# Expert weights of a hybrid decoder step: the load of the ring from half pieces in seven buffers to pairs in three

## The chip, the cores and the metric

The kernel runs on one NeuronCore of a Trainium2 chip. The metric is device time in microseconds (us): the median of the timed runs, with the kernel before and the changed kernel run on the same chip.

## The reference

One inference step of a two-layer trunk on 256 prompt tokens and 8 single-token samples, width 1024, all in float32. Layer 0 mixes tokens (gated linear attention beside a short convolution) and applies a dense SwiGLU. Layer 1 is an S5 state-space mixer followed by a mixture of experts. Only the last part matters here:

```
logits = xt @ w_router                      # 264 tokens, 8 experts, top 2
for e in range(8):
    he = silu(xt @ w_gate[e]) * (xt @ w_up[e])        # 1024 -> 3584
    y += comb[:, e:e+1] * (he @ w_down[e])            # 3584 -> 1024
```

The weights of the eight experts are 8 x 3 x 1024 x 3584 float32 numbers, 352 MB, and each is read from HBM once.

## The kernel before, in words

Every engine has one instruction stream, written out by hand, with semaphores between them. SyncE (SP) issues the weight loads in program order, TensorE (PE) multiplies, ScalarE (ACT) and VectorE (DVE) split weights into a high and a low part where products need both, and move results.

**Pieces, halves, units.** An expert has 21 pieces (gate, up and down in seven chunks) of 2 MB. A piece is loaded as two *halves* of 1 MB (128 partitions x 8 KB), one DMA each, and used as four *units* of 0.5 MB. All experts together are 336 halves, numbered 0 to 335 here in the order in which they are loaded and used.

**Buffers.** Three ring tiles of 2 MB hold six halves. A seventh half lies in the tile `hT` (`half_ring`, with `HALVES = 7`). Ten spare buffers serve halves 0 to 33 besides. From half 36 on there are only the seven: the load of half *m* waits until half *m - 7* is used up (semaphore `raw_used`, counted in units), and it tells its landing by its buffer's own semaphore (`half_loaded`). The lines are `load` (first full job), `load_first` (halves 0 to 41) and the loop over `m` at line 831 (halves 84 to 335).

**Jobs.** Halves 0 to 41 are the first lot: 64 tokens, raw float32 products (`FIRST_LOT`). Halves 42 to 83 are one full job of 128 tokens, whose weights ACT and DVE split first (L666, L671), six units ahead of PE; there `raw_used` is counted by DVE's split. Halves 84 to 335 are the list `MIX`: five more lots of 64 tokens, and one big expert of 128 + 64 tokens whose 21 pieces are strewn among the lots' pieces.

**A lot's piece** needs 32 matmuls straight from the ring (`hidden_pair`, `down_pair`), each unit counting `raw_used` at its last matmul. **A big piece** first needs the same raw products for 64 tokens over all four units, and then, unit by unit, the split products for 128 tokens (`hidden_lot`, `down_lot`); there a unit counts `raw_used` only at its *first split* matmul. In a chunk of a lot stand gate, the turning of the chunk before (L2988), up and down. The order of `MIX` is 17 lot pieces; then seven groups of three big pieces, with three lot pieces between the big pieces of a group and six between two groups; and ten lot pieces behind the last.

The wait of PE for a half stands in `loaded_unit`, that of ACT in `split_hi` and in its own `mix`. SP's stores of results (`y_rows`) stand in the same stream between the loads. The host lays the weights out so that each half is one contiguous megabyte (`laid_out`).

Of the kernel before, what the change touches and what calls it, by code (L numbers as in the profile page):

```python
# [15 lines left out]
P = 128  # L16
# [13 lines left out]
EXPERTS = 8  # L30
# [7 lines left out]
RING = 3  # L38
# [160 lines left out]
def hybrid_trunk(nc, x_prompt, x_sample, c_prompt, c_sample, state_gla, state_conv, state_s5_re, state_s5_im,  # L199
# [11 lines left out]
    with ExitStack() as ctx:  # L211
# [382 lines left out]

        def ring_place(h):

            return (h - 2 * SPARE) % HALVES

        def loaded_count(j, h):

            return 16 * (NH // HALVES) * j + 16 * ((h - 2 * SPARE) // HALVES + 1)

        SPARE_GROUPS = (0, 0, 0, 1, 1, 1, 2, 2, 3, 3)

        def spare_group(m):

            return SPARE_GROUPS[m % DEEP - 2]
# [13 lines left out]
        def wait_first_half(eng, m):  # L621


            if is_spare(m):
                g = spare_group(m)
                eng.wait_ge(spare_loaded[g], 16 * SPARE_GROUPS.count(g) * (m // DEEP + 1))
            elif m < 2 * DEEP + 2:
                eng.wait_ge(half_loaded[first_place(m)], 16 * ((m if m < 2 else m - SPARE if m < 2 + DEEP else m - 2 * SPARE) // HALVES + 1))
            else:
                eng.wait_ge(half_loaded[ring_place(m)], loaded_count(0, m))  # L630

        UNIT = HALF // 2
        hi_slots, lo_slots = ([w[i // 2][:, UNIT * (i % 2):UNIT * (i % 2) + UNIT] for i in range(6)] for w in (w_hi, w_lo))
# [3 lines left out]
        def unit_count(j, u):  # L637

            return NU * j + DENSE_HALVES + u + 1
# [22 lines left out]
        def split_hi(act, j, s, u):  # L662

            if u % 2 == 0:
                act.wait_ge(half_loaded[ring_place(u // 2)], loaded_count(j, u // 2))
            act.activation(hi_slots[u % AHEAD], raw_unit(u), ACT.Copy).then_inc(hi_ready, 1)  # L666

        def split_lo(dve, s, u, done):
# [62 lines left out]
        def _(sp):  # L731
# [6 lines left out]

            def load(j, h, e):

                sp.wait_ge(raw_used, unit_count(j, 2 * (h - HALVES) + 1))
                sp.dma_start(half_ring[ring_place(h)], expert_rows[bass.ds(e * (NH * P) + P * h, P), :])\
                    .then_inc(half_loaded[ring_place(h)], 16)

            glu_tiles = dense_halves[-1][2]
            spare_free = [[(out_stored, 16 * 9), (y_moved, 2)]]
# [3 lines left out]

            def load_first(h):

                if h >= DEEP:
                    sp.wait_ge(raw_used, unit_count(0, 2 * (h - (DEEP if h < 2 * DEEP + 2 else HALVES)) + 1))
                elif is_spare(h):
                    for what, n in spare_free[h - 2]:
                        sp.wait_ge(what, n)
                elif first_place(h) < 2 * RING:
                    sp.wait_ge(*used[NPIECES - RING + first_place(h) // 2])
                else:  # L760
                    sp.wait_ge(xt_full, 6)
                sp.dma_start(first_buffer(h), expert_rows[P * h:P * h + P, :])\
                    .then_inc(spare_loaded[spare_group(h)] if is_spare(h) else half_loaded[first_place(h) if h < 2 * DEEP + 2 else ring_place(h)], 16)

            def store_lot(rows, src):

# [64 lines left out]
            for m in range(NH * BIG, NH * EXPERTS):  # L831
                item = stream[(m - NH * BIG) // 2]
                name, k, c = item
                sp.wait_ge(raw_used, unit_count(0, 2 * (m - HALVES) + 1))
                h = 2 * kinds.index((name[4:] if k is None else name, c)) + m % 2
                e = big_expert if k is None else lot_experts[k - 1]
                sp.dma_start(half_ring[ring_place(m)], expert_rows[bass.ds(e * (NH * P) + P * h, P), :])\
                    .then_inc(half_loaded[ring_place(m)], 16)
                if m == NH * BIG + HALVES + 3:
                    sp.wait_ge(y_ready, 2 * BIG)  # L840
                    at = FULL_ROW + P * (BIG - 2)
                    sp.dma_start(y_rows[at:at + P, :], y_job.rearrange("q a b -> q (a b)")).then_inc(y_row_stored, 16)
                if m in y_due:
                    item = y_due[m]
                    sp.wait_ge(y_ready, Y_COUNT[item])
                    if item[0] == "big_down":
                        at = FULL_ROW + P * (BIG - 1)
                        sp.dma_start(y_rows[at:at + P, :], y_job.rearrange("q a b -> q (a b)")).then_inc(y_row_stored, 16)
                        store_lot(BIG_ROW, y_b)
                    else:  # L850
                        store_lot(LOT_ROW + LOT * (item[1] - 1), y_lot)
# [327 lines left out]
        def _(act):  # L1179
# [447 lines left out]
            def mix(items):  # L1627

                for item in items:
                    name, k, c = item  # L1630
                    if name in ("big_gate", "big_up", "big_down"):
                        for q in range(4):
                            n, u = UNIT_AT[item] + q, big_unit(item, q)
                            if q % 2 == 0:
                                act.wait_ge(half_loaded[ring_place(n // 2)], loaded_count(0, n // 2))
                            big_slot_free(act, u)
                            act.activation(hi_slots[u % AHEAD], raw_unit(n), ACT.Copy).then_inc(hi_ready, 1)  # L1637
                    if name == "up":
                        act.wait_ge(raw_used, mix_count(item, 3))
                        act.activation(g_act_lot[:, c % 2, :], lot_bank(c)[:, 0:256], ACT.Silu).then_inc(g_ready, 1)  # L1640
                    if name == "big_gate":
                        act.wait_ge(gate_full, NCHK * BIG_SPLIT + c + 1)
                        act.activation(g_act[:, c % 2, :], bank[0][:, :], ACT.Silu)
                        act.activation(g_act_b[:, c % 2, :], bank[1][:, 0:256], ACT.Silu).then_inc(g_ready, 1)
                    if name == "big_turn":
                        act.wait_ge(ht_full, TURN_AT[item])
                        act.activation(h_b[c % 2], bank[1][:, 0:256], ACT.Copy)
                        act.activation(h_t[c % 2][0], bank[0][:, :], ACT.Copy).then_inc(ht_hi_ready, 1)
                    if name == "x_full":
                        for half in range(2):  # L1650
                            xg_hi(0, half, (4, 5))
                    if name == "x":
                        act.wait_ge(lots_turned, k + 3)
                        act.activation(xg_raw.rearrange("q a b -> q (a b)"), bank[6][:, :], ACT.Copy).then_inc(xg_lots_ready, 1)
                    if item in Y_COUNT:
                        if name == "big_down":
                            act.wait_ge(down_done, NCHK * (BIG_SPLIT + 1))
                            act.wait_ge(y_row_stored, 16 * BIG_SPLIT)
                            act.activation(y_b, bank[3][:, :], ACT.Copy)
                            for i in range(2):  # L1660
                                ins = act.activation(y_job[:, i, :], bank[4 + i][:, :], ACT.Copy)
                            ins.then_inc(y_ready, 2)
                        else:
                            act.wait_ge(raw_used, mix_count(item, 3))
                            if k:
                                act.wait_ge(y_lots_stored, LOTS_STORED[item])
                            act.activation(y_lot if k else y_b, bank[7][:, :], ACT.Copy).then_inc(y_ready, 2)
                            if k == 0:
                                for u in range(AHEAD):
                                    split_hi(act, 1, 0, u)  # L1670
# [687 lines left out]
        def _(pe):  # L2358
# [605 lines left out]
            def mix(items):  # L2964

                def loaded_unit(n):

                    if n % 2 == 0:
                        if n < NU:
                            wait_first_half(pe, n // 2)  # L2970
                        else:
                            pe.wait_ge(half_loaded[ring_place(n // 2)], loaded_count(0, n // 2))

                if items is MIX:
                    pe.wait_ge(xg_lo_ready, 2 * BIG_SPLIT + 2)
# [116 lines left out]
def laid_out(inputs):  # L3092
# [6 lines left out]
        blocks.append(np.asarray(inputs[name])[layer][r:r + P * k, c0:c0 + n].reshape(k, P, n).transpose(1, 0, 2).ravel())  # L3099
    out["dense_rows"] = np.concatenate(blocks)  # L3100
    gate, up, down = (np.asarray(inputs[n])[0] for n in ("w_exp_gate", "w_exp_up", "w_exp_down"))
    rows = np.empty((EXPERTS, 2 * EXPERT_PIECES, P, HALF), gate.dtype)
    for m, (kind, c) in enumerate(KINDS):
        if kind == "down":
            piece = down[:, W * c:W * c + W, :].reshape(EXPERTS, 2, 2, P, D)
        else:
            piece = (gate if kind == "gate" else up)[:, :, W * c:W * c + W].reshape(EXPERTS, 2, 4, P, W)
        rows[:, 2 * m:2 * m + 2] = piece.transpose(0, 1, 3, 2, 4).reshape(EXPERTS, 2, P, HALF)
    out["expert_rows"] = rows.reshape(-1, HALF)
    return out  # L3110


# [19 lines left out]
```

## Time and profile before

| | us |
|---|---|
| median of 3 runs | 1525.88 (1524.11 to 1528.27) |
| the profiled execution | 1524.88 |
| its span, first to last instruction | 1523.0 |
| PE busy | 1400.8 (92%) |
| VectorE busy | 649.5 (43%) |
| ScalarE busy | 531.8 (35%) |
| GpSimd busy | 110.0 (7%) |

A *row* of the trace's views is either a stretch of time with the share that each engine was busy, a group of instructions, or one step of the chain of work that ended last, with its start and its length in us. The share of the DMA queues is a mean over the 16 DMA engines of the core; 1.00 means that all of them moved data all the time. GB/s is what they moved. "us to landing" of a DMA is counted from its issue by SP to the semaphore that tells that all of it has landed.

### The profile page before, as it was taken

The page shows a single profiled execution, that of the slowest core. Times are in us where ns is not written, and L with a number is a line of the kernel's source. Part 1 is how long each engine was busy: PE and PEld are TensorE (multiplying, and loading weights), DVE is VectorE, ACT ScalarE, POOL GpSimd, SP SyncE. Part 2 cuts the span into 40 slices and gives each one's busy share as a digit, 9 for nine tenths or more (in the row PEclk, how much of TensorE's full clock was granted, in tenths as well). Part 3 has the DMA queues.
Part 4 walks back from the last instruction along what each step waited for, and adds up shares of the span by engine and source line. Part 5 has one row for each costly group of instructions (what it writes and reads, how often), then busy time and mean ns, then how long its engine had stood idle before and what let it go on. Part 6 is the DMA issues. An engine that isn't in the chain of part 4 may idle for free.

```text
span 1523.0 us, 22700 instructions
## 1 busy us (share of the span) xinstructions
PE 1400.8 (92%) x9466; PEld 998.2 (66%) x9466; DVE 649.5 (43%) x989; ACT 531.8 (35%) x852; POOL 110.0 (7%) x222
## 2 busy tenths in 40 slices
PE   7998979999988989999899988999999999999983
PEld 3786859998867678755588734555465555555541
DVE  2545664466646986420599501223131313122304
ACT  2731454541235666330587401212121212121203
POOL 1005210000001220051000000000000000000001
PEclk9997989999999889999999999999999999999997
DMA  9763479443564426889999999999999999999993
GB/s 380 287 274 116 155 300 387 173 149 134 202 235 194 167 84 243 346 348 423 421 397 395 396 411 421 420 421 421 421 421 421 421 421 422 416 421 416 414 419 144
DMA packets 65084, 497.17 MB, mean 326 GB/s; under 512 B 7536, under 2 KB 7807, under 8 KB 13776
## 3 DMA queue, kind: packets, MB, share of 16 engines
q1 hardware_dynamic: 59202, 473.27, 76.7%
q0 software_dynamic: 5232, 21.20, 3.7%
q8 instruction: 76, 1.25, 0.3%
q10 hardware_dynamic: 542, 1.20, 0.2%
q14 instruction: 32, 0.26, 0.0%
HBM read 477.27 MB, written 18.39 MB: 325 GB/s over the span
## 4 chain that ended last, share of the span: by engine, by line
PE 47%; DMA 12%; DVE 2%; issue 1%; ACT 0%; POOL 0%; SPq 0%; ACTq 0%; DVEq 0%; POOLq 0%
PE bank L2364 45%; DMA ring<-in_expert_rows_dram 11%; DMA hT<-in_expert_rows_dram 1%; PE bank L2988 1%; DVE hT L2183 0%; DMA fT<-y_rows,row_i 0%; DMA y_rows<-arena 0%; DVE arena L2345 0%; PE bank L2930 0%; PE bank L3019 0%; PE bank L2862 0%; PE bank L2809 0%; PE bank L3017 0%; DVE arena L2337 0%; DVE arena L2347 0%
## 5 line engine op out<-in xcount | busy, mean ns | idle before, releaser
L2364 PE MATMUL bank<-ring,fT 128*64 128x256 f32 (+1 forms) x3136 | 431.3, 425 | 28.7 <-DMA ring<-in_expert_rows_dram 25.8
L2364 PEld LDWEIGHTS bank<-ring,fT 128*64 128x64 f32 x3136 | 216.8, 137 | 222.4 <-issue 90.2
L2364 PE MATMUL bank<-parts,w_hi 128*128 128x264 f32 x1600 | 306.5, 293 | 24.3 <-DVE parts L1751 21.6
L2364 PEld LDWEIGHTS bank<-parts,w_hi 128*128 128x128 f32 x1600 | 256.8, 195 | 34.5 <-issue 14.5
L2364 PE MATMUL bank<-parts,w_lo 128*128 128x264 f32 x800 | 231.6, 289 | 0.0
L2364 PE MATMUL bank<-w_hi,parts 128*128 128x512 f32 x672 | 202.8, 397 | 3.3 <-DVE w_lo L671 3.3
L577 DVE TENSOR_TENSOR w_lo<-ring,w_hi 128x2048 fp32r<-128x2048 f32 x50 | 114.9, 2302 | 139.9 <-ACT w_hi L571 139.7
L2364 PEld LDWEIGHTS bank<-parts,w_lo 128*128 128x128 f32 x800 | 155.5, 194 | 0.0
L2364 PEld LDWEIGHTS bank<-w_hi,parts 128*128 128x128 f32 x672 | 124.7, 189 | 40.1 <-issue 11.2
L1640 ACT ACTIVATE sq<-bank 128x256 f32<-128x256 f32 x42 | 16.1, 384 | 371.3 <-PE bank L2364 371.3
L2364 PE MATMUL bank<-w_lo,parts 128*128 128x512 f32 x336 | 122.4, 391 | 0.0
L2302 DVE COPY fT<-bank 128x256 f32<-128x256 f32 x42 | 17.8, 423 | 240.9 <-PE bank L2988 240.9
L2294 DVE TENSOR_TENSOR w_lo<-ring,w_hi 128x1024 fp32r<-128x1024 f32 x72 | 84.7, 1221 | 55.3 <-ACT w_hi L1637 53.6
L571 ACT ACTIVATE w_hi<-ring 128x2048 fp32r<-128x2048 f32 x50 | 95.2, 1910 | 9.0 <-PE bank L2364 7.1
L2298 DVE TENSOR_TENSOR sq<-sq,bank 128x256 f32<-128x256 f32 x42 | 17.7, 421 | 183.0 <-ACT sq L1640 183.0
L671 DVE TENSOR_TENSOR w_lo<-ring,w_hi 128x1024 fp32r<-128x1024 f32 x72 | 86.0, 1222 | 11.2 <-ACT w_hi L666 7.6
L1202 ACT ACTIVATE arena<-bank 128x264 f32<-128x264 f32 (+2 forms) x89 | 34.4, 389 | 158.6 <-PE bank L2364 158.6
L1637 ACT ACTIVATE w_hi<-ring 128x1024 fp32r<-128x1024 f32 x72 | 71.8, 1049 | 40.8 <-DMA ring<-in_expert_rows_dram 40.7
L666 ACT ACTIVATE w_hi<-ring 128x1024 fp32r<-128x1024 f32 x72 | 75.3, 1060 | 17.5 <-PE bank L2364 14.2
L2364 PE MATMUL bank<-hT,fT 128*64 128x256 f32 (+1 forms) x512 | 74.7, 429 | 6.1 <-DMA hT<-in_expert_rows_dram 3.9
L2364 PE MATMUL bank<-arena,ring 128*128 128x264 f32 x352 | 79.2, 387 | 0.0
L2364 PEld LDWEIGHTS bank<-arena,ring 128*128 128x128 f32 x352 | 66.7, 190 | 12.1 <-issue 0.8
(499 smaller groups left out, 1346.0 us busy)
## 6 DMA issues: line engine op xcount, KB each, us to landing
ring<-in_expert_rows_dram SPq DMA_DIRECT2D x271, 1024.0 KB, 12.4
ring<-in_dense_rows_dram SPq DMA_DIRECT2D x48, 2048.0 KB, 8.2
hT<-in_expert_rows_dram SPq DMA_DIRECT2D x45, 1024.0 KB, 12.5
ring<-in_dense_rows_dram SPq DMA_DIRECT2D x8, 1408.0 KB, 6.2
plain_hi<-in_expert_rows_dram SPq DMA_DIRECT2D x6, 1024.0 KB, 9.8
plain_lo<-in_expert_rows_dram SPq DMA_DIRECT2D x6, 1024.0 KB, 11.7
x_rows<-arena POOLq DMA_DIRECT2D x1, 5632.0 KB, 16.7
arena<-in_expert_rows_dram SPq DMA_DIRECT2D x4, 1024.0 KB, 12.5
```

The costliest lines, as they stand in the source:

```text
L571: act.activation(hi, raw, ACT.Copy).then_inc(hi_ready, 1)
L577: dve.tensor_tensor(lo, raw, hi.bitcast(F32), ALU.subtract).then_inc(raw_used, 1)
L666: act.activation(hi_slots[u % AHEAD], raw_unit(u), ACT.Copy).then_inc(hi_ready, 1)
L671: dve.tensor_tensor(lo_slots[u % AHEAD], raw_unit(u), hi_slots[u % AHEAD].bitcast(F32), ALU.subtract).then_inc(done, 1)
L1202: act.activation(out, tile_bank(tile[0])[0:rows, 0:n], func, **more).then_inc(acc_free, 1)
L1637: act.activation(hi_slots[u % AHEAD], raw_unit(n), ACT.Copy).then_inc(hi_ready, 1)
L1640: act.activation(g_act_lot[:, c % 2, :], lot_bank(c)[:, 0:256], ACT.Silu).then_inc(g_ready, 1)
L2294: dve.tensor_tensor(lo_slots[u % AHEAD], raw_unit(n), hi_slots[u % AHEAD].bitcast(F32), ALU.subtract).then_inc(big_lo_ready, 1)
L2298: dve.tensor_tensor(h_act_lot[:, c % 2, :], g_act_lot[:, c % 2, :], lot_bank(c)[:, 256:512], ALU.mult)\
L2302: dve.tensor_copy(h_raw[c % 2], lot_bank(c)[:, 0:256]).then_inc(ht_lo_ready, 1)
L2364: return pe.matmul(out, lhsT, rhs, start=start, stop=stop, skip_group_check=True)
L2988: ins = pe.transpose(lot_bank(c)[:, P * q:P * q + P], h_act_lot[:, c % 2, P * q:P * q + P], ident[:, :])
```

## The change

From half 36 on, both halves of a piece are loaded by one DMA of 2 MB, 16 KB a partition, into a whole ring tile. There are three such places and no seventh buffer; `hT` is used for the first 34 halves alone. A pair's load waits for the second half of the piece that held its tile, that is, for half *m - 5* where *m* is the pair's first half. PE and ACT wait for the pair. The last piece of all is still loaded as two halves, each with a semaphore of its own. The host lays the two halves of a piece side by side in a partition's row; loads of single halves read 8 KB out of a row of 16 KB.

```diff
         def ring_place(h):
-            return (h - 2 * SPARE) % HALVES
+            return (h - 2 * DEEP) % (2 * RING)
+        pair_ring = [ring[(NPIECES + i) % RING] for i in range(RING)]
+        def pair_loaded(h):
+            return half_loaded[ring_place(h) // 2 * 2]
         def loaded_count(j, h):
-            return 16 * (NH // HALVES) * j + 16 * ((h - 2 * SPARE) // HALVES + 1)
+            return 16 * (NH // (2 * RING)) * j + 16 * ((h - 2 * DEEP) // (2 * RING) + 3)
+        def wait_loaded(eng, j, h):
+            eng.wait_ge(pair_loaded(h), loaded_count(j, h))
...
             def load(j, h, e):
-                sp.wait_ge(raw_used, unit_count(j, 2 * (h - HALVES) + 1))
-                sp.dma_start(half_ring[ring_place(h)], expert_rows[bass.ds(e * (NH * P) + P * h, P), :])\
-                    .then_inc(half_loaded[ring_place(h)], 16)
+                if h % 2:
+                    return
+                sp.wait_ge(raw_used, unit_count(j, 2 * (h - 2 * RING + 1) + 1))
+                sp.dma_start(pair_ring[ring_place(h) // 2][:, :], expert_rows[bass.ds(e * (EXPERT_PIECES * P) + P * (h // 2), P), :])\
+                    .then_inc(pair_loaded(h), 16)
...
             def load_first(h):
+                if h >= 2 * DEEP + 2:
+                    if h % 2 == 0:
+                        sp.wait_ge(raw_used, unit_count(0, 2 * (h - (2 * RING if h < 2 * DEEP + 6 else 2 * RING - 1)) + 1))
+                        sp.dma_start(pair_ring[ring_place(h) // 2][:, :], expert_rows[P * (h // 2):P * (h // 2) + P, :])\
+                            .then_inc(pair_loaded(h), 16)
+                    return
...
             for m in range(NH * BIG, NH * EXPERTS):
...
-                sp.wait_ge(raw_used, unit_count(0, 2 * (m - HALVES) + 1))
-                sp.dma_start(half_ring[ring_place(m)], expert_rows[bass.ds(e * (NH * P) + P * h, P), :])\
-                    .then_inc(half_loaded[ring_place(m)], 16)
+                if m % 2 == 0:
+                    sp.wait_ge(raw_used, unit_count(0, 2 * (m - 2 * RING + 1) + 1))
+                if m // 2 == NH * EXPERTS // 2 - 1:
+                    sp.dma_start(half_ring[ring_place(m)], expert_rows[bass.ds(at, P), HALF * (m % 2):HALF * (m % 2) + HALF])\
+                        .then_inc(half_loaded[m % 2], 16)
+                elif m % 2 == 0:
+                    sp.dma_start(pair_ring[ring_place(m) // 2][:, :], expert_rows[bass.ds(at, P), :])\
+                        .then_inc(pair_loaded(m), 16)
```

The waits of ACT (`split_hi`, `mix`) and of PE (`loaded_unit`, `wait_first_half`) call `wait_loaded` instead of waiting for the half.

## Rows read from the trace of the kernel before

**Rows 1.** The page's 40 slices of the span: DMA share, GB/s.

```profile
DMA  9763479443564426889999999999999999999993
GB/s 380 287 274 116 155 300 387 173 149 134 202 235 194 167 84 243 346 348 423 421 397 395 396 411 421 420 421 421 421 421 421 421 421 422 416 421 416 414 419 144
```

**Rows 2.** Stretches: window, length, busy us of each engine, clock, DMA share, GB/s.

```profile
57.00:65.00 8.00, 8.00 (x63) 7.44 (x62) 0.00 (x0) 7.39 (x10) 0.00 (x0) 1.00 1.00 429
...
866.00:886.00 20.00, 19.57 (x162) 11.37 (x160) 1.96 (x4) 1.37 (x3) 0.00 (x0) 1.00 0.92 352
893.00:943.00 50.00, 40.15 (x264) 17.56 (x262) 2.96 (x7) 1.54 (x4) 0.00 (x0) 1.00 1.01 421
1010.00:1085.00 75.00, 73.85 (x496) 43.02 (x494) 19.30 (x24) 15.32 (x20) 0.00 (x0) 1.00 1.01 421
```

**Rows 3.** PE's waits for loads from 946 to 1476 us: total, times, longest.

```profile
PE bank L2364 <- DMA ring<-in_expert_rows_dram: 13.3, 21, 2.0
PE bank L2364 <- DMA hT<-in_expert_rows_dram: 2.1, 5, 0.6
```

**Rows 4.** The chain that ended last: start, length, what.

```profile
762.38 0.44 PE bank L2930 x4
...
779.19 0.44 PE bank L2930 x4
...
880.60 13.11 DMA ring<-in_expert_rows_dram
...
913.40 15.21 DMA ring<-in_expert_rows_dram
...
930.79 15.22 DMA ring<-in_expert_rows_dram
...
1073.60 0.37 PE bank L2988 x2
1073.97 10.49 PE bank L2364 x80
1084.46 0.37 PE bank L2988 x2
...
1183.62 0.37 PE bank L2988 x2
...
1204.55 0.22 PE bank L2988 x2
...
1224.61 0.37 PE bank L2988 x2
...
1476.38 15.20 DMA ring<-in_expert_rows_dram
```

**Rows 5.** Weight loads issued at 859, at 868 and from 119 to 136 us: landing.

```profile
ring<-in_expert_rows_dram SPq DMA_DIRECT2D x1, 1024.0 KB, 10.2
...
ring<-in_expert_rows_dram SPq DMA_DIRECT2D x1, 1024.0 KB, 4.8
...
ring<-in_dense_rows_dram SPq DMA_DIRECT2D x2, 2048.0 KB, 7.3
```

**Rows 6.** SP's issues one by one: halves 90, 91, 92 and 126.

```profile
859.13 0.33 SPq L837 DMA_DIRECT2D ring<-in_expert_rows_dram  x1
...
867.99 0.33 SPq L837 DMA_DIRECT2D ring<-in_expert_rows_dram  x1
...
869.71 0.33 SPq L837 DMA_DIRECT2D ring<-in_expert_rows_dram  x1
...
952.71 0.33 SPq L837 DMA_DIRECT2D ring<-in_expert_rows_dram  x1
```

**Rows 7.** PE in order of time in the first big piece (halves 118, 119).

```profile
946.05 1.95 PE L2364 MATMUL bank<-ring,fT 128*64 128x256 f32 x16 [0.53 <-DMA ring<-in_expert_rows_dram]
947.92 0.73 PE L2364 MATMUL bank<-w_hi,parts 128*128 128x512 f32 x2
...
952.14 0.62 PE L2364 MATMUL bank<-w_hi,parts 128*128 128x512 f32 x2
...
953.59 3.67 PE L2364 MATMUL bank<-ring,fT 128*64 128x256 f32 x32
957.19 0.44 PE L2988 MATMUL bank<-ident,sq 128*128 128x128 f32 x2
```

More of the change, by code:

```diff
@@ L629, in wait_first_half @@
             else:
-                eng.wait_ge(half_loaded[ring_place(m)], loaded_count(0, m))
+                wait_loaded(eng, 0, m)
         UNIT = HALF // 2
@@ L664, in split_hi @@
             if u % 2 == 0:
-                act.wait_ge(half_loaded[ring_place(u // 2)], loaded_count(j, u // 2))
+                wait_loaded(act, j, u // 2)
             act.activation(hi_slots[u % AHEAD], raw_unit(u), ACT.Copy).then_inc(hi_ready, 1)
@@ L751, in load_first @@
             def load_first(h):
+                if h >= 2 * DEEP + 2:
[4 more added lines that the diff above has]
+                    return
                 if h >= DEEP:
-                    sp.wait_ge(raw_used, unit_count(0, 2 * (h - (DEEP if h < 2 * DEEP + 2 else HALVES)) + 1))
+                    sp.wait_ge(raw_used, unit_count(0, 2 * (h - DEEP) + 1))
                 elif is_spare(h):
@@ L761, in load_first @@
                     sp.wait_ge(xt_full, 6)
-                sp.dma_start(first_buffer(h), expert_rows[P * h:P * h + P, :])\
-                    .then_inc(spare_loaded[spare_group(h)] if is_spare(h) else half_loaded[first_place(h) if h < 2 * DEEP + 2 else ring_place(h)], 16)
+                sp.dma_start(first_buffer(h), expert_rows[P * (h // 2):P * (h // 2) + P, HALF * (h % 2):HALF * (h % 2) + HALF])\
+                    .then_inc(spare_loaded[spare_group(h)] if is_spare(h) else half_loaded[first_place(h)], 16)
             def store_lot(rows, src):
@@ L833, in _ @@
                 name, k, c = item
-                sp.wait_ge(raw_used, unit_count(0, 2 * (m - HALVES) + 1))
-                h = 2 * kinds.index((name[4:] if k is None else name, c)) + m % 2
                 e = big_expert if k is None else lot_experts[k - 1]
-                sp.dma_start(half_ring[ring_place(m)], expert_rows[bass.ds(e * (NH * P) + P * h, P), :])\
-                    .then_inc(half_loaded[ring_place(m)], 16)
+                at = e * (EXPERT_PIECES * P) + P * kinds.index((name[4:] if k is None else name, c))
+                if m % 2 == 0:
[6 more added lines that the diff above has]
+                        .then_inc(pair_loaded(m), 16)
                 if m == NH * BIG + HALVES + 3:
@@ L1634, in mix @@
                             if q % 2 == 0:
-                                act.wait_ge(half_loaded[ring_place(n // 2)], loaded_count(0, n // 2))
+                                wait_loaded(act, 0, n // 2)
                             big_slot_free(act, u)
@@ L2971, in loaded_unit @@
                         else:
-                            pe.wait_ge(half_loaded[ring_place(n // 2)], loaded_count(0, n // 2))
+                            if n // 2 == NH * EXPERTS - 1:
+                                pe.wait_ge(half_loaded[1], 16 * 4)
+                            else:
+                                wait_loaded(pe, 0, n // 2)
                 if items is MIX:
@@ L3101, in laid_out @@
     gate, up, down = (np.asarray(inputs[n])[0] for n in ("w_exp_gate", "w_exp_up", "w_exp_down"))
-    rows = np.empty((EXPERTS, 2 * EXPERT_PIECES, P, HALF), gate.dtype)
+    rows = np.empty((EXPERTS, EXPERT_PIECES, P, 2, HALF), gate.dtype)
     for m, (kind, c) in enumerate(KINDS):
@@ L3107, in laid_out @@
             piece = (gate if kind == "gate" else up)[:, :, W * c:W * c + W].reshape(EXPERTS, 2, 4, P, W)
-        rows[:, 2 * m:2 * m + 2] = piece.transpose(0, 1, 3, 2, 4).reshape(EXPERTS, 2, P, HALF)
-    out["expert_rows"] = rows.reshape(-1, HALF)
+        rows[:, m] = piece.transpose(0, 1, 3, 2, 4).reshape(EXPERTS, 2, P, HALF).transpose(0, 2, 1, 3)
+    out["expert_rows"] = rows.reshape(-1, 2 * HALF)
     return out
```

## The prediction, made before the changed kernel was run

> **What bounds the kernel now.** I read the page's slices first. From the 18th slice on (some 650 us) the DMA engines are busy all the time, at 421 GB/s in slice after slice, down to the last but one [rows 1]. Then the stretches: from 893 to 943 us the share is 1.01 and PE works 40.2 of 50 us; from 1010 to 1085 us the DMA share is the same and PE works 73.9 of 75 us [rows 2]. Third, PE's waits: between 946 and 1476 us it waits only 13.3 + 2.1 = 15.4 us for loads [rows 3]. So while big pieces are mixed in, DMA is the bound, and PE stands 3% behind it: two limits nearly level, with buffers between them. Last the chain: at the end and from 880 to 946 us it goes through loads, each step back to the use that freed the load's buffer [rows 4].
>
> The time of a load follows from the chain. 913.40 + 15.21 = 928.61 and 930.79 + 15.22 = 946.01 are the landings of halves seven apart (each load was released by the use of the half that landed seven earlier); 17.40 / 7 = 2.486 us a half, **4.97 us a piece**. Of the 15.2 us from issue to landing, more than ten are time in the queue. That surplus is what the seven buffers buy.
>
> **The change, part by part.** *The transfer itself.* Loads of 16 KB a partition stand in the trace: the dense weights. Where they follow one another without a gap they move 429 GB/s against 421 [rows 2], 2.097 MB / 429 = **4.89 us a pair**, 0.08 less than two halves. It counts only where DMA is the bound; in the first lot and the full job PE's pace hides it.
>
> *The fixed part.* A 2 MB load into an empty queue lands 7.3 us after its issue [rows 5], so 7.3 - 4.89 = 2.4 us are not transfer. Half 91, issued when one load was still under way, landed after 4.8 us [rows 5]: 4.8 - 2.49 = 2.3. I take 7.25 us from issue to landing, between the two. As long as another pair is still moving, this is hidden. It shows when a tile comes free too late.
>
> *The full job.* There DVE's splits free the halves, and a chunk of six halves takes 779.19 - 762.38 = 16.81 us [rows 4], 2.80 a half. A pair is issued when the last half of its tile is split; its own first half is due four halves later, 11.2 us, and it lands after 7.25. The 3.9 us left, and the six units that PE has split ahead, cover the loads of token rows that go between. I put this at nothing; without that cover it would cost what lands late, a few us.
>
> *The passage from the full job to the lots.* The lots use a half in 10.49 / 6 = 1.75 us [rows 4], so from here on DMA is late. Before, half 90 was issued at 859.13 and landed 10.2 us later, at 869.3; half 91 was issued at 867.99, when half 84 was used up [rows 5, 6]. After, the pair 90/91 waits for half 85, used up at 869.71 (the row of half 92), and lands at 869.71 + 7.25 = 876.96. The pairs to 98/99 follow at 4.89 each: 896.5. Before, half 98 landed at 880.60 + 13.11 = 893.71 and 99 at 896.2. But the time before holds other traffic: from 869.3 to 893.71 eight halves need 19.9 us and took 24.4, of which 1.0 was a gap ahead of half 91 (867.99 + 4.8 is 3.5 behind 869.3, not 2.5); the window 866 to 886 has 352 GB/s [rows 2]. These 3.5 us come after the new gap and stay. **+3.8 us** at half 99. The nine pairs from there to the first big piece give back 9 x 0.08 = **-0.7**.
>
> *The big pieces.* This is the term that decides. Let a big piece's pair land at T while PE waits. PE needs 3.60 us for 32 raw matmuls (953.59 to 957.19), then from its first split matmul to the issue that waits for the last unit 952.71 - 947.92 = 4.79 [rows 6, 7]. With 0.05 to start, its tile's next load is issued at T + 8.44 and lands no earlier than T + 15.69. The two other tiles keep DMA busy until T + 9.78, and the third landing would be due at T + 3 x 4.89 = T + 14.67. **DMA stands still for 1.0 us behind each big piece.** Before, the same piece freed its first half after its second unit, and five more halves, 12.4 us, lay in the queue.
>
> One group, big piece to big piece (four pieces), then takes 15.69 + 4.89 + 0.05 = 20.63 us by way of the tile, or what PE needs: 1224.61 - 1204.55 = 20.06 without and 1204.55 - 1183.62 = 20.93 with the turning of the big piece [rows 4]. A group has one of each: 20.63 + 20.93. From its third big piece to the next group are seven pieces: 15.69 + 4 x 4.89 + 0.05 = 35.30 by the tile (PE alone needs 9.3 + 2 x 10.86 = 31). Sum for 15 pieces 76.86 us; transfer alone is 15 x 4.89 = 73.35, and before it was 15 x 4.97 = 74.6. So a group holds 3.5 us of idle DMA: seven groups, **+24.5**. The 109 pieces from half 118 on are 0.08 faster each: **-9.0**.
>
> *Other traffic.* From the landing of half 119 at 946.0 to the last one at 1476.38 + 15.20 = 1491.58 [rows 4] are 216 halves, 537.0 us of transfer; it took 545.6. The 8.6 us are stores and whatever else used the engines. Idle DMA can take it in, though only two of four pieces in a group lie on the way that counts: half of it, **-4.3** (0 to -8.6).
>
> *The end.* The last piece comes in halves, PE a little later behind the pair before it: +0.4. SP has half as many issues and waits, on no path.
>
> Sum: 3.8 - 0.7 + 24.5 - 9.0 - 4.3 + 0.4 = **+14.7 us**, to 1524.88 + 14.7 = 1539.6. The profiled run lies 1.0 below the median shown, inside its runs' spread, and I leave it so. Rounded down for the fixed part, which is the least certain: **1539 us**.
>
> What the Trainium skill says here: "DMA: Bandwidth & Descriptors" ("Anatomy of one DMA") fits a DMA that GpSimd issues as 2.0 us plus bytes over 436 GB/s, 6.8 us for a pair by estimate; these are issued by SP. The 7.3 us of [rows 5] are half a microsecond above that; by the page's figure a big piece would leave 0.6 us of idle instead of 1.0, and the sum would be about +7.
>
> **Rivals.** *A: three tiles are cover enough, and the faster transfer counts alone.* The tile would have to be issued again by T + 7.4, or PE reach big pieces only when the queue is full for another reason. Then 118 pairs x 0.08 = -9.7, the passage +3.8: 1519. For it speaks that PE waits only 15 us in this stretch today [rows 3]; against it, that the issue at 952.71 came 6.7 us after the landing of the second half even though the first half's products were done by then [rows 6, 7]; with the pair they come on top. "SBUF — State Buffer" of the Trainium skill ("The DMA setup-cost knee") advises the largest single transfer for what is bound by DMA; here that would be this rival.
>
> *B: PE's pace takes the place of the tile's.* If the way from use to landing is some 0.6 us shorter than I count (a queue that is not quite empty hides part of the fixed time), groups cost PE's own 20.06 + 20.93 and 34.8 for the rest, 75.8 + 0.1: +1.3 a group against before instead of +2.3, and the idle takes in all 8.6 us of other traffic: 3.8 - 0.7 + 7 x 1.3 - 0.8 (the ten pieces at the end) - 8.6 + 0.4 = +3: 1528, no difference that can be told.
>
> *C: the larger rows bring nothing.* The dense loads were measured beside other work; if a pair takes 4.97 us in this stretch too, a group takes 20.71 + 20.93 + 35.62 = 77.26 us, 2.7 more than before, and the passage costs 4.2: 4.2 + 7 x 2.7 - 4.3 + 0.4 = +19, 1544. Against it: 429 GB/s came while PE and ACT were busy [rows 2].
>
> **How the numbers follow.** Forecast 0.55, B 0.17, A 0.13, C 0.15. A measurement of this kernel can tell about 0.3%, 4.6 us, from no change. A is faster; B is mostly the same; the forecast and C are slower: 0.13, 0.17, 0.70. The forecast's own range is 1532 to 1546 (other traffic taken in fully or not at all, the fixed part 0.2 us either way times 21). For 8 in 10 the range goes down to 1524, through B to the edge of A, and up to 1547 with C.
>
> **What would show it.** In the changed profile: pairs of 2048 KB, landing 4.9 us apart from 900 to 945 us, at 428 to 430 GB/s; a gap in the transfers from 867 to 872 us; from 946 us on a mean below 421 GB/s, near 410, and a DMA share under 1; SP's wait for a big piece's tile ending 8.4 us after that pair's landing; PE's waits for loads between 946 us and the end well over 15 us, at the third or fourth piece behind a big one. I am wrong if the share stays at 1.01 through the groups (A), if PE waits no more than now (B), or if the landings are 4.97 apart (C).

## The result: 70 us slower

| | before | after |
|---|---|---|
| median, us | 1525.64 | 1595.64 |
| lowest to highest, us | 1524.11 to 1528.27 | 1592.82 to 1596.87 |
| span of the profiled execution, us | 1523.0 | 1593.1 |

The ratio is 1.0449, 95% interval 1.0435 to 1.0464. The direction was forecast; the time lies 49 us above the upper end of the range that was given.

The page of the changed kernel, its slices of DMA share and GB/s:

```profile
DMA  9752588344726256899998999999999898999994
GB/s 376 296 234 106 204 316 333 144 153 146 284 106 263 108 210 270 354 420 409 377 396 340 401 415 366 395 366 384 383 388 397 339 399 347 399 380 364 377 387 151
```

Against [rows 1]: where slice after slice stood at 421 GB/s, the numbers now go up and down between 339 and 415. The digits of the DMA share hardly show it, because a digit 9 stands for anything from 90% up. The bytes are the better witness.

The changed kernel's stretches: window, length, busy us of each engine, clock, DMA share, GB/s.

```profile
866.00:886.00 20.00, 18.08 (x132) 12.30 (x133) 2.23 (x4) 2.56 (x5) 0.00 (x0) 0.96 0.82 312
872.00:877.00 5.00, 5.00 (x50) 3.31 (x46) 0.26 (x1) 0.15 (x1) 0.00 (x0) 1.00 0.41 113
...
893.00:943.00 50.00, 37.39 (x252) 19.23 (x252) 2.54 (x6) 1.15 (x3) 0.00 (x0) 0.93 0.99 412
946.00:1476.00 530.00, 475.53 (x3118) 282.88 (x3116) 119.39 (x145) 99.44 (x135) 0.00 (x0) 0.98 0.94 379
1010.00:1085.00 75.00, 65.75 (x453) 38.74 (x452) 14.26 (x19) 11.08 (x16) 0.00 (x0) 1.00 0.95 380
```

Against [rows 2] the stretch from 1010 to 1085 us lost a tenth of its bytes a second (421 to 380), and PE with it (73.85 to 65.75 us). The waits of PE from 946 to 1476 us, against 13.3 and 2.1 us in [rows 3]:

```profile
PE bank L2387 <- DMA ring<-in_expert_rows_dram: 53.9, 38, 2.7
```

**Where the 70 us are.** The landings of the expert loads, one by one, split them in two. The first big piece (halves 118 and 119) had landed at 946.01 us [rows 4]; now it lands at 957.31, +11.3. The last load landed at 1491.58 us and now lands at 1560.77, +69.2. So the stretch of big pieces and what follows costs 58 us, the full job and the passage 11.

The stretch, load by load: for each pair from the first big piece on I took the time since the landing before it, less 4.885 us of pure transfer. The table sorts this excess by the *lead*, the time by which SP issued the load ahead of the landing before it.

| lead, us | loads | excess, us | median from issue to landing, us |
|---|---|---|---|
| below 1 | 2 | 6.5 | 7.7 |
| 1 to 2 | 17 | 30.7 | 7.8 |
| 2 to 3 | 8 | 12.8 | 9.4 |
| 3 to 4 | 7 | 9.7 | 9.7 |
| 4 to 5 | 17 | 8.1 | 9.9 |
| 5 and more | 57 | 8.0 | |
| all | 108 | 75.8 | |

Before, every half had a lead above 5 us, and the excess over 2.486 us a half was 8.6 us in all. The difference, 75.8 - 8.6 = 67.2, less some 9 us that the pairs win in transfer, is the 58 us. Sorted by place instead, the first load issued behind each of the 21 big pieces has 39.1 us of the excess, **the second 24.9**, the third 4.6, and all others 7.2. (The kernel's `MIX` isn't as regular as described above: three lot pieces stand between the big pieces of a group in four of the seven groups, two to four in the others, and five to seven between groups. The places here are those of the kernel.)

The first big piece shows how. PE in order of time in the changed kernel, from the landing at 957.31 on:

```profile
957.36 3.67 PE L2387 MATMUL bank<-ring,fT 128*64 128x256 f32 x32 [1.13 <-DMA ring<-in_expert_rows_dram]
960.96 0.73 PE L2387 MATMUL bank<-w_hi,parts 128*128 128x512 f32 x2
...
965.18 0.61 PE L2387 MATMUL bank<-w_hi,parts 128*128 128x512 f32 x2
...
966.63 3.67 PE L2387 MATMUL bank<-ring,fT 128*64 128x256 f32 x32
970.23 0.44 PE L3014 MATMUL bank<-ident,sq 128*128 128x128 f32 x2
970.60 7.11 PE L2387 MATMUL bank<-ring,fT 128*64 128x256 f32 x48
...
980.02 3.65 PE L2387 MATMUL bank<-ring,fT 128*64 128x512 f32 x16 [1.31 <-DMA ring<-in_expert_rows_dram]
```

SP's two issues behind it in the changed kernel, each with its landing (KB, us to landing):

```profile
965.74 0.33 SPq L860 DMA_DIRECT2D ring<-in_expert_rows_dram  x1
ring<-in_expert_rows_dram SPq DMA_DIRECT2D x1, 2048.0 KB, 7.7
...
970.49 0.33 SPq L860 DMA_DIRECT2D ring<-in_expert_rows_dram  x1
ring<-in_expert_rows_dram SPq DMA_DIRECT2D x1, 2048.0 KB, 9.4
```

The raw products end at 961, PE's last unit of split products starts with the row at 965.18, and at 965.74 the tile is issued again: 8.43 us after the landing. It lands at 973.39, 7.65 later. Then the second load: PE is through with the next piece (the row at 966.63) at 970.3, the load is issued at 970.49, 2.9 us before the landing at 973.39, and one would think that the fixed part is covered. It takes 9.4 us, lands at 979.89, 6.50 and not 4.89 behind its predecessor, and PE stands 1.31 us waiting for it (the row at 980.02).

### The profile page after: what moved, and what is told of

Its sections match the earlier page's. It is cut to its first block, busy times and chain, and to the rows that moved or that the text cites. A ratio compares the mean times of both kernels' runs of the same rounds, so it can differ in the third digit from the quotient of the medians.

```text
span 1593.1 us, 22259 instructions
## 1 busy us (share of the span) xinstructions
PE 1418.4 (89%) x9466; PEld 1017.7 (64%) x9466; DVE 647.6 (41%) x989; ACT 525.8 (33%) x852; POOL 111.4 (7%) x222
## 4 chain that ended last, share of the span: by engine, by line
PE 38%; DMA 22%; DVE 2%; ACT 1%; issue 1%; POOL 0%; SPq 0%; DVEq 0%; ACTq 0%; POOLq 0%
PE bank L2387 37%; DMA ring<-in_expert_rows_dram 22%; DVE w_lo L681 1%; DMA fT<-y_rows,row_i 0%; ACT w_hi L676 0%; ACT hT L1511 0%; DVE arena L2368 0%; PE bank L3014 0%; PE bank L2832 0%; DMA y_rows<-arena 0%; DVE arena L2360 0%; DVE arena L2370 0%; SPq L860 0%; PE bank L2953 0%; POOL arena L1196 0%
## 5 line engine op out<-in xcount | busy, mean ns | idle before, releaser
L2387 PE MATMUL bank<-ring,fT 128*64 128x256 f32 (+1 forms) x3624 | 508.5, 434 | 88.2 <-DMA ring<-in_expert_rows_dram 84.7
L2387 PEld LDWEIGHTS bank<-ring,fT 128*64 128x64 f32 x3624 | 266.5, 140 | 309.7 <-issue 156.9
L2317 DVE TENSOR_TENSOR w_lo<-ring,w_hi 128x1024 fp32r<-128x1024 f32 x84 | 97.3, 1220 | 111.9 <-ACT w_hi L1660 111.9
L1660 ACT ACTIVATE w_hi<-ring 128x1024 fp32r<-128x1024 f32 x84 | 81.8, 1046 | 82.8 <-DMA ring<-in_expert_rows_dram 82.8
L681 DVE TENSOR_TENSOR w_lo<-ring,w_hi 128x1024 fp32r<-128x1024 f32 x84 | 98.0, 1221 | 20.8 <-ACT w_hi L676 18.7
L676 ACT ACTIVATE w_hi<-ring 128x1024 fp32r<-128x1024 f32 x84 | 83.8, 1052 | 28.9 <-DMA ring<-in_expert_rows_dram 22.5
L2387 PEld LDWEIGHTS bank<-w_lo,parts 128*128 128x128 f32 x336 | 63.4, 189 | 13.7
```

Of the source, the lines that this page charges most:

```text
L681: dve.tensor_tensor(lo_slots[u % AHEAD], raw_unit(u), hi_slots[u % AHEAD].bitcast(F32), ALU.subtract).then_inc(done, 1)
L2317: dve.tensor_tensor(lo_slots[u % AHEAD], raw_unit(n), hi_slots[u % AHEAD].bitcast(F32), ALU.subtract).then_inc(big_lo_ready, 1)
L2387: return pe.matmul(out, lhsT, rhs, start=start, stop=stop, skip_group_check=True)
```

## The experiments

Theories that the runs are to tell apart: *cover*, that the loads come out too late because three tiles, each released and awaited as a whole, leave too little in the queue; *kind of load*, that DMAs of 2 MB with 16 KB rows are themselves slower or later; and *big piece*, that the late release of the big piece's tile, the term of the forecast, is the whole loss.

### Seventh buffer given up, nothing else

From the changed kernel; each half is released, loaded and waited for by itself again, in six buffers:

```diff
-                if m % 2 == 0:
-                    sp.wait_ge(raw_used, unit_count(0, 2 * (m - 2 * RING + 1) + 1))
...
-                    sp.dma_start(pair_ring[ring_place(m) // 2][:, :], expert_rows[bass.ds(at, P), :])\
+                sp.wait_ge(raw_used, unit_count(0, 2 * (m - 2 * RING) + 1))
+                sp.dma_start(half_ring[ring_place(m)], expert_rows[bass.ds(at, P), HALF * (m % 2):HALF * (m % 2) + HALF])\
```

> Gives up the seventh buffer alone: from half 36 on six half buffers, each half loaded by its own 1 MB DMA of 8 KB rows as soon as the same half of the piece before is used up. Theory T (a load must be issued some 5 us before its predecessor lands, else it lands 1.5 to 2 us late; the pair's tile comes free too late for that): with halves the first half of a big piece is issued again 6 us ahead, the second 5.7 us ahead, so 1526 to 1532. Rival S (the seventh buffer is what is missing): most of the 70 us, 1570 or more. Rival R (2 MB loads of 16 KB rows are slower in themselves in this stretch): as before the change, 1524 to 1530.

Measured: 1533.06 us against 1527.87, ratio 1.0036 (1.0018 to 1.0053). That is 1 us above the first forecast of the expectation and far from the second; the buffer is worth some 5 us. Excess from half 118 on: 12.5 us. (Against the kernel before, the host's layout differs too, 8 KB out of rows of 16 KB; the eight halves below have that layout and move the same 421 GB/s.)

### Both halves issued together

As above, but both halves wait for the second half of the piece that held the tile, so two DMAs of 1 MB go out at the moment at which the changed kernel issues one of 2 MB. PE and ACT still wait for each half.

```diff
-                sp.wait_ge(raw_used, unit_count(0, 2 * (m - 2 * RING) + 1))
+                sp.wait_ge(raw_used, unit_count(0, 2 * (m - 2 * RING + (m % 2 == 0)) + 1))
```

> Six half buffers and 1 MB DMAs of 8 KB rows, but both halves of a piece are issued together, when the second half of the piece that held the tile is used up, as the pair is; they land and are waited for one by one. Theory T: behind a big piece the first of the two is issued 3.2 us before its predecessor lands instead of 6, late by the rule of 5 us, so a good part of the loss comes without any 2 MB load: 1545 to 1580. Rival R (the 16 KB rows): no loss, 1524 to 1532.

Measured: 1558.89 us, ratio 1.0214 (1.0172 to 1.0256), 26 us more than the run before. The coarse release alone costs this. The stretch and PE's waits in it:

```profile
946.00:1476.00 530.00, 497.60 (x3267) 285.11 (x3268) 132.12 (x157) 110.14 (x146) 0.00 (x0) 1.00 0.99 398
...
PE bank L2379 <- DMA ring<-in_expert_rows_dram: 30.4, 62, 1.3
```

398 GB/s, and 30.4 us of waits in 62 short pieces. Of the 37.6 us of excess, 34 loads with leads of 3 to 5 us have 23.4.

### Both halves issued together and awaited together

```diff
-            eng.wait_ge(pair_loaded(h), loaded_count(j, h))
+            for i in (h // 2 * 2, h // 2 * 2 + 1):
+                eng.wait_ge(pair_loaded(i), loaded_count(j, i))
```

> As e2 (six half buffers, 1 MB DMAs of 8 KB rows, both halves of a piece issued together), and PE and ACT now wait for both halves of a piece before they begin it, as they do for a pair. All that is left against the changed kernel is one 2 MB DMA against two of 1 MB. Theory T (time counts, not the kind of load: PE begins a big piece 2.5 us later, so its tile is issued again 1.3 us instead of 3.2 us ahead): near the changed kernel, 1585 to 1612. Rival R (the 2 MB load of 16 KB rows is what costs): near e2, 1555 to 1568.

Measured: 1601.7 us against 1527.57, ratio 1.0493 (1.0462 to 1.0524). Its stretch and its waits:

```profile
946.00:1476.00 530.00, 473.36 (x3105) 287.70 (x3103) 118.92 (x144) 99.64 (x135) 0.00 (x0) 0.98 0.95 378
...
PE bank L2380 <- DMA ring<-in_expert_rows_dram: 55.5, 41, 2.8
```

These are the rows of the changed kernel (379 GB/s, 53.9 us of waits), with no DMA of 2 MB in that stretch. So the kind of load isn't the cause. Awaiting both halves costs another 43 us: PE starts a piece one half, 2.5 us, later, is through with it later, and all releases shift: 17 loads have leads below 2 us, where the run before had none below 2 and 20 of 3 to 4. By the medians the changed kernel is 6 us faster than this run, which would fit the faster transfer of its rows, but the two intervals just touch.

### A big piece's tile released earlier

The changed kernel, with a big piece counted as used at its raw products; SP waits for VectorE's last split as well. PE's split products no longer hold the tile.

```diff
                 if m % 2 == 0:
                     sp.wait_ge(raw_used, unit_count(0, 2 * (m - 2 * RING + 1) + 1))
+                    held = stream[(m - 2 * RING - NH * BIG) // 2] if m - 2 * RING >= NH * BIG else None
+                    if held and held[1] is None:
+                        sp.wait_ge(big_lo_ready, big_unit(held, 3) + 1)
...
-                            hidden_pair(bank[1], 256 * up, xg_b, n + q, q)
+                            hidden_pair(bank[1], 256 * up, xg_b, n + q, q).then_inc(raw_used, 1)
...
-                                hidden_lot(bank[0], u, q, raw_done=raw_used).then_inc(done, 1)
+                                hidden_lot(bank[0], u, q).then_inc(done, 1)
```

> The changed kernel, with one thing else: a big piece counts its units as used at its raw products, and SP waits besides for VectorE's last split of that piece, so the tile comes free some 6.2 us after the pair's landing instead of 8.4. Theory T: each of 21 big pieces gets the 1.0 to 1.4 us of its own wait back and part of what follows it; the load is still only 3.6 us ahead, so not all: 1555 to 1580. Rival R: no change, 1590 to 1600. If the waits at big pieces are not where the time goes, no change either.

Measured: 1586.49 us, ratio 1.0382 (1.0362 to 1.0402): some 10 us of the 70 come back, fewer than the expectation's first forecast has. The edit did its work. The tile is issued again 5.96 to 6.00 us after the landing in 18 of 21 big pieces, instead of 8.4 to 8.6, and the excess of the first load behind them falls from 39.1 to 5.7 us. But the second load's goes from 24.9 to 34.4 and the third's from 4.6 to 13.7. The gap moves on to the next tile, which PE still uses up when it comes to it. This is what tells against *big piece*: with the forecast's own term nearly gone, 63.4 us of excess are left (in the profiled execution, which took 1580.51 us).

### The loads alone

No computation: the kernel only loads, first 120 pairs into three tiles, then 96 halves into six, and an engine holds each tile for a set time before the next load of it may go. The outputs are zeros. Its time says nothing; its loads show what a lead is worth.

```diff
+USES, PER_USE = (3, 4, 5, 6, 7, 8, 9, 10), 15
+HALF_USES, PER_HALF_USE = (4, 6, 8, 9.5), 24
...
+                if before is not None:
+                    sp.wait_ge(used[loads[before][2]], loads[before][3])
...
+                if pair:
+                    sp.dma_start(ring[tile][:, :], expert_rows[P * piece:P * piece + P, :]).then_inc(sem_of(n), 16)
```

> Leaves the whole computation out: only weight loads, and users that hold each tile for a set time after its landing. First 2 MB pairs in three tiles, held by ScalarE, VectorE and TensorE for some 3 to 10 us, 15 loads each; then 1 MB halves in six buffers, held by four engines for some 4 to 9.5 us, 24 each. Read is the spacing of two landings against how long before its predecessor's landing a load was issued. Theory T: pairs 4.88 us apart as long as they are issued 5 us or more ahead, 6 us or more apart when issued 1 to 3 us ahead. The fixed part alone, as in the prediction: 4.88 down to 2.4 us ahead. Rival R: over 4.88 at any lead. Halves: 2.49 apart down to some lead, which tells whether it is a time or a number of loads.

Five of its loads, SP's issue and then KB and us to landing: two pairs into a queue that is empty or 0.2 us from it (307.99 and 215.38), two pairs behind one still under way (54.35, with a lead of 3.3 us; 100.12, with 2.3), and a half (953.66, with 3.75):

```profile
215.38 0.33 SPq L274 DMA_DIRECT2D ring<-in_expert_rows_dram  x1
ring<-in_expert_rows_dram SPq DMA_DIRECT2D x1, 2048.0 KB, 7.9
...
307.99 0.33 SPq L274 DMA_DIRECT2D ring<-in_expert_rows_dram  x1
ring<-in_expert_rows_dram SPq DMA_DIRECT2D x1, 2048.0 KB, 7.6
...
54.35 0.33 SPq L274 DMA_DIRECT2D ring<-in_expert_rows_dram  x1
ring<-in_expert_rows_dram SPq DMA_DIRECT2D x1, 2048.0 KB, 9.0
...
100.12 0.33 SPq L274 DMA_DIRECT2D ring<-in_expert_rows_dram  x1
ring<-in_expert_rows_dram SPq DMA_DIRECT2D x1, 2048.0 KB, 9.6
...
953.66 0.33 SPq L277 DMA_DIRECT2D ring<-in_expert_rows_dram  x1
ring<-in_expert_rows_dram SPq DMA_DIRECT2D x1, 1024.0 KB, 7.3
```

A pair into an empty queue takes 7.6 to 8.0 us. With leads of 3.0 to 3.9 us it mostly takes 8.9 to 9.1, so part of the load still shows: gaps of 5.2 to 5.9 us. (One with a lead of 3.1 us took 8.0 and showed nothing. Leads of 2.3 gave 7.7, 7.8 and once 9.6.) From 4.2 us of lead on the pairs come 4.9 us apart, but for a few. Halves: 4.9 to 5.1 us into an empty queue, mostly 6 to 7.3 with leads of 2.5 to 3.8, and 2.5 us apart from 3.9 on, as a rule. So the lead that is needed is a time, some four to five microseconds, and about the same for 1 MB as for 2 MB. The load that took 9.6 us landed at 109.77, 7.31 us behind its predecessor; in that time there is no store, and PE does nothing:

```profile
102.46:109.77 7.31, 0.00 (x0) 0.00 (x0) 3.67 (x3) 0.00 (x0) 0.00 (x0) 0.50 0.99 397
```

The loads are late much as in the kernel, so neither PE nor the stores are the cause.

### Four tiles

The changed kernel with a fourth tile of 16 KB a partition, laid over `hT` and nine small tensors that are dead by then. A pair now waits for half *m - 7* (*m* its first half). The loop for jobs beyond the eighth, which this input doesn't enter, keeps three tiles.

```diff
-        hT = sb("hT", [P, KT, T])
+        fourth = sb("fourth", [P, 4296])
...
-            return (h - 2 * DEEP) % (2 * RING)
+            return (m - 2 * DEEP) % (2 * RING + 2)
...
-                    sp.wait_ge(raw_used, unit_count(0, 2 * (m - 2 * RING + 1) + 1))
+                    sp.wait_ge(raw_used, unit_count(0, 2 * (m - 2 * RING - 1) + 1))
```

> The changed kernel with a fourth tile of 16 KB a partition (it lies over hT and small tables that are dead by then): four pairs, eight halves. The loop for overflow lots, which these inputs do not enter, keeps three tiles. A big piece's tile is then issued again 14.67 - 8.44 = 6.2 us ahead of its predecessor's landing, a lot piece's over 10. Theory T: no load comes late any more, and what is left is the faster transfer, 118 pairs x 0.08 to 0.09 us: 1513 to 1524 beside 1526 to 1528 before. Rival R (pairs cost in themselves): 1560 or more. Rival S2 (PE is the bound as soon as DMA is faster): 1522 to 1529.

Measured: 1523.31 us against 1527.57, ratio 0.9974 (0.9963 to 0.9984): a small gain over the kernel before, with the whole interval under 1. Its slices, two stretches and PE's waits:

```profile
GB/s 382 300 268 111 166 298 386 167 153 135 202 232 194 167 93 236 345 345 421 428 393 399 373 419 427 425 411 423 423 422 419 427 428 428 424 427 417 428 413 132
...
893.00:943.00 50.00, 40.21 (x282) 20.76 (x280) 2.96 (x7) 1.54 (x4) 0.00 (x0) 0.97 1.01 429
946.00:1476.00 530.00, 514.97 (x3468) 305.80 (x3468) 132.53 (x162) 110.65 (x151) 0.00 (x0) 1.00 1.00 422
...
PE bank L2397 <- DMA ring<-in_expert_rows_dram: 11.3, 10, 2.7
PE bank L2397 <- DMA fourth<-in_expert_rows_dram: 2.5, 3, 1.1
```

The same DMAs of 2 MB, awaited whole, with the same late release of the big piece (8.4 to 8.7 us in 11 of 21, later in the others), lose 13.1 us beyond transfer instead of 75.8. This settles it for *cover*. (The time lies in the range of the expectation's S2 as well: PE works 515 of the 530 us, so the two limits are again nearly level.)

### The four tiles as eight halves

```diff
-                if m % 2 == 0:
-                    sp.wait_ge(raw_used, unit_count(0, 2 * (m - 2 * RING - 1) + 1))
...
-                    sp.dma_start(pair_ring[ring_place(m) // 2][:, 0:PIECE], expert_rows[bass.ds(at, P), :])\
+                sp.wait_ge(raw_used, unit_count(0, 2 * (m - 2 * RING - 2) + 1))
+                sp.dma_start(half_ring[ring_place(m)], expert_rows[bass.ds(at, P), HALF * (m % 2):HALF * (m % 2) + HALF])\
```

> The four tiles of the run before, used as eight half buffers: each half is loaded by a DMA of its own, 8 KB a partition, released and waited for by itself. If the gain over the kernel before came from the faster transfer of rows of 16 KB (4.89 us a pair instead of 4.97), this kernel has none of it: its loads are issued at least as far ahead as with seven halves, where the whole stretch held only 8.6 us beyond pure transfer, so 1525 to 1530 us, ratio 0.998 to 1.002. If it came from the cover of the fourth tile, this kernel has more cover still: 1518 to 1524, ratio 0.995 to 0.998.

Measured: 1524.72 us against 1526.33, ratio 0.9997 (0.9988 to 1.0006). More cover than the kernel before had brings nothing: the leads are all above 8 us, the excess is 8.7 us (8.6 before), and from 893 to 943 us the trace has 421 GB/s:

```profile
893.00:943.00 50.00, 39.76 (x266) 17.48 (x264) 2.54 (x6) 1.46 (x4) 0.00 (x0) 1.00 1.01 421
```

So the 4 us that four tiles of pairs win are the faster rows (the intervals of the two runs don't overlap).

### Four tiles and the earlier release

The edit of the earlier release, put on the four tiles.

> Four tiles of pairs, and a big piece's tile counted as used at its raw products and at VectorE's last split instead of at PE's first split product of its last unit. If what four tiles still lose (13.1 us beyond pure transfer from half 118 on, against 8.6 before) are loads that are issued too late behind big pieces, 2 to 5 us less than with four tiles alone: 1518 to 1522, ratio 0.994 to 0.997. If cover is enough with four tiles and the rest is stores and PE's own pace, no difference from four tiles: ratio 0.996 to 0.999.

Measured: 1521.7 us, ratio 0.9964 (0.9951 to 0.9976). The excess falls to 10.6 us, as the first expectation wanted, but the interval overlaps that of four tiles alone. Whether the last 1.5 us are real stays open.

### The 70 us as a ladder

| step | ratio to before | us above before (by the ratio) |
|---|---|---|
| six halves, each by itself | 1.0036 | +5.5 |
| both halves issued together | 1.0214 | +33 |
| and awaited together | 1.0493 | +75 |
| one DMA of 2 MB instead (the change) | 1.0449 | +68 (+70 by the medians) |
| the same with a fourth tile | 0.9974 | -4 |

## Why the prediction failed in size

**The bound, and the direction: right.** DMA was the limit in this stretch, three tiles gave too little cover, and part of the loss shows as idle DMA (from 946 to 1476 us a share of 0.94 for 1.01).

**The release of the big piece's tile: right.** Forecast was T + 8.44; in 18 of the 21 big pieces it is 8.43 to 8.57 after the landing. The others have 8.84, 10.23 and 10.53. In the last two, TensorE's granted clock was at the lower of its levels (1.2 GHz) for some 3 us, after PE had waited 2.6 and 2.0 us for the load, and the 32 raw matmuls took 5.36 us instead of 3.67. The loads issued behind these two pieces have 6.5 us of the excess (the row "below 1" of the table). They are two of six such stretches between 946 and 1476 us; over all of it the granted clock was 0.98, against 1.00 before. The first of the two, and PE in it:

```profile
1229.40:1232.60 3.20, 3.20 (x18) 2.27 (x16) 3.15 (x3) 2.85 (x4) 0.00 (x0) 0.50 1.02 428
...
1228.47 5.36 PE L2387 MATMUL bank<-ring,fT 128*64 128x256 f32 x32 [2.62 <-DMA ring<-in_expert_rows_dram]
```

**The fixed part: the step that failed.** The prediction took "7.25 us from issue to landing" and "as long as another pair is still moving, this is hidden". The first half of that is 0.4 us short: the load at 965.74 took 7.65, and pairs into an empty queue took 7.6 to 8.0. The row used was the dense one with 7.3 [rows 5]. Worse is the second half. A pair issued behind one that is still moving is *not* hidden by a lead of 2.4 us, the fixed part that the prediction reckoned with; with 2 to 4 us of lead it takes 9.4 to 9.7 us in the kernel (medians of the table). That was the case for the second load behind the big pieces (leads of 2.7 to 4.9 us), which stood in no term of the sum. The trace of the kernel before already held such a row: the dense load issued at 204.02 us, 2.4 us before the landing of the one ahead (199.07 + 7.4), took 8.5 us.

**The big pieces, +24.5: mis-sized, and only one of three loads.** The load that the term names cost 39.1 us, at a median of 1.5 us a big piece where 1.0 was forecast. The second and the third cost 24.9 and 4.6, which the forecast had at nothing: "the two other tiles keep DMA busy" was true of their transfers and not of the release that comes next. Terms from the first big piece on gave 24.5 - 9.0 - 4.3 + 0.4 = +11.6; measured were +58.

**The full job, "at nothing": wrong by about 6 us** (its last pair landed at 857.77 us, half 83 at 851.51 before). The cover named was 3.9 us of slack and PE's six split units. Many pairs there came out 3.2 to 4.6 us ahead of the landing before them, which is just the reach in which a load is late: the one issued at 847.49 landed at 857.77, 6.65 us behind its predecessor. ACT's waits for loads at the split, from 737 to 870 us, first in the changed kernel, then before:

```profile
ACT w_hi L676 <- DMA ring<-in_expert_rows_dram: 22.5, 15, 3.7
```

```profile
ACT w_hi L666 <- DMA ring<-in_expert_rows_dram: 3.1, 4, 1.2
ACT w_hi L666 <- DMA hT<-in_expert_rows_dram: 1.5, 1, 1.5
```

4.6 us became 22.5, and not all of it could be caught up. The release of half 85's tile came at 875.23 instead of 869.71 [rows 6].

**The passage, +3.8 at half 99 and +3.1 at the first big piece: the mechanism right, the start late.** The gap was forecast from 867 to 872 us; the window with 113 GB/s is 872 to 877, moved by the 5.5 us of the full job. The first big piece landed at +11.3. The full job's lateness makes 5.5 of the missing 8.2 us. For the rest, the pair behind the gap took 8.97 us instead of 7.25 (why longer than into an empty queue elsewhere is not shown), and the pair issued at 907.04 with a lead of 4.2 us landed 1.4 us late; the window from 893 to 943 us has 412 GB/s.

**The faster transfer, 4.89 us a pair: right.** Pairs with lead enough land 4.88 to 4.90 apart. This refutes rival C, with the eight halves as its test.

**Rival A (1519 us)** named the condition under which it would come true: that three tiles are cover enough. They aren't, but with four the time is 1523, through the very term of A. **Rival B (1528 us)** counted on a way from use to landing some 0.6 us shorter, because the queue isn't quite empty; the table has medians of 7.7 us or more from issue to landing, where 7.25 were counted.

The Trainium skill's "DMA: Bandwidth & Descriptors" ("Anatomy of one DMA") gives, for DMAs issued by GpSimd, a constant of about 2.0 us beside bytes over 436 GB/s, 6.8 us for a pair by estimate. For these, issued by SP, 7.6 to 8.0 were measured in an empty queue, and what is exposed is not a constant: it depends on the lead. The Trainium skill's "SBUF — State Buffer" ("The DMA setup-cost knee") advises the largest single transfer for what DMA bounds. Here that is worth 4 us where a fourth tile holds the queue full, and it costs 70 us where the larger transfer is paid for with the depth of the queue.

**What stays open** is why a load issued 2 to 4 us ahead takes longer than one into an empty queue. The run with loads alone excludes PE's work and the stores, and the halves exclude the size of the rows. One thing the traces do show: the DMA engines don't stand still in that time. Three stretches of the changed kernel, each from one landing to the next; they end with that of the last load ahead of the gap (967.05 us) and those of the first and the second load behind the first big piece (973.39 and 979.89):

```profile
962.18:967.05 4.87, 4.87 (x24) 3.72 (x25) 0.88 (x1) 0.32 (x1) 0.00 (x0) 1.00 0.78 269
967.05:973.39 6.34, 6.34 (x60) 3.99 (x56) 0.42 (x1) 0.56 (x2) 0.00 (x0) 1.00 0.89 351
973.39:979.89 6.50, 5.32 (x36) 2.21 (x30) 0.85 (x2) 0.98 (x2) 0.00 (x0) 1.00 0.99 406
```

In the 6.50 us before the second load lands they moved 6.50 x 406 = 2.64 MB at a share of 0.99, and that load has 2.10; no store goes in that time. So some of the bytes belonged to loads behind it; with the loads alone it was 7.31 x 397 = 2.90 MB. The idle time lies earlier, some of it even before the load ahead has landed. So a late landing in the table is not always the place where the DMA engines were idle. Why bytes of a later load move before an earlier one has landed is not shown.

## What to carry to other kernels

Count the cover of a prefetch ring as the time by which each load is issued ahead of the landing before it, for every load of the cycle and not only for the one behind the slowest use: here it had to be four to five microseconds, for loads of 1 MB and of 2 MB alike. Joining two loads makes the release coarser and the start later, and the two add up (some 26 and 43 us by the medians of the runs), so here the larger transfer needed another buffer of the larger size, not the same memory in fewer places. And when a forecast hides a fixed cost behind a running transfer, look for a row of the trace with just that lead; a row of an empty queue is no bound from above.

## What the hardware did that I had not expected

- A 2 MB load issued 2 to 4 us before the running one lands takes 9.4 to 9.7 us in the kernel, against 7.7 to 7.8 with less lead; a half with 2.5 to 3.8 us mostly takes 6 to 7.3 us, against 5.0. In this range a little more lead hardly brings the landing forward.
- The DMA share shows less of the loss than the bytes do: from 946 to 1476 us it went from 1.01 to 0.94, by 7%, where the bytes a second went from 420 to 379, by 10%; in the page's slices it stayed a 9 nearly everywhere.
- In a queue that is never short, rows of 16 KB move 429 GB/s and rows of 8 KB 421, at 1.01 of DMA share both. The dense loads had shown that beside other work [rows 2]; it holds for the experts' weights too.
